# Layer 1's modulation vectors computed on VectorE from transposed weight pieces, in feed-forward and in-projection stages, in place of matrix products inside attention

**Profile.** The page is one execution under the profiler, slowest core; times in us unless marked ns, Lnnn a source line. Parts: engine busy times, 40 slices in busy tenths (PEclk is TensorE's granted clock), DMA queues, the critical chain, the costliest instruction groups (busy, mean ns, idle before and its releaser), DMA issues.

```text
span 2486.4 us, 38095 instructions
## 1 busy us (share of the span) xinstructions
PE 2396.5 (96%) x14832; PEld 2041.9 (82%) x14832; DVE 1826.2 (73%) x2483; ACT 1494.0 (60%) x1960; POOL 27.5 (1%) x86
## 2 busy tenths in 40 slices
PE   8997999999999899999999999989999999999998
PEld 6875788888887688898888899788888888888886
DVE  5548766567565776676666657578898898898997
ACT  4246465465444666556665545666777777777775
POOL 0000000000000000010000001000000000000000
PEclk9999999999999999999999999999999999999999
DMA  8244345555543555554245545246998998999996
GB/s 338 102 153 196 152 161 187 187 186 188 188 165 138 221 186 186 186 179 153 86 149 190 186 169 196 71 151 240 373 358 340 371 360 343 364 362 350 359 359 252
DMA packets 81606, 564.55 MB, mean 227 GB/s; under 512 B 9296, under 2 KB 12640, under 8 KB 13600
## 3 DMA queue, kind: packets, MB, share of 16 engines
q1 hardware_dynamic: 80112, 559.97, 60.3%
q0 software_dynamic: 1328, 2.25, 0.3%
HBM read 559.97 MB, written 1.05 MB: 226 GB/s over the span
## 4 chain that ended last, share of the span: by engine, by line
PE 60%; DVE 4%; ACT 2%; issue 1%; DVEq 0%; ACTq 0%
PE psum L244 58%; DVE ring_lo L238 1%; ACT ring_hi L235 1%; PE psum L2422 1%; PE psum L731 1%; ACT Z L792 0%; ACT hT L784 0%; DVE xT L337 0%; DVE hT L398 0%; DVE hT L1483 0%; ACT Z L784 0%; DVE xT L665 0%; DVE Z L1460 0%; DVE Z L1461 0%; DVE xT L663 0%
## 5 line engine op out<-in xcount | busy, mean ns | idle before, releaser
L238 DVE TENSOR_TENSOR ring_lo<-ring,ring_hi 128x2048 fp32r<-128x2048 f32 x477 | 1092.2, 2291 | 272.7 <-ACT ring_hi L235 267.1
L235 ACT ACTIVATE ring_hi<-ring 128x2048 fp32r<-128x2048 f32 x477 | 912.2, 1914 | 332.4 <-PE psum L244 328.2
L244 PE MATMUL psum<-h_parts,ring_hi 128*128 128x512 f32 (+1 forms) x3184 | 860.1, 350 | 10.3 <-DVE h_parts L451 4.1
L244 PE MATMUL psum<-h_parts,ring_lo 128*128 128x256 f32 (+1 forms) x2464 | 601.0, 290 | 0.0
L244 PEld LDWEIGHTS psum<-h_parts,ring_hi 128*128 128x128 f32 x3184 | 514.9, 190 | 36.7 <-issue 12.4
L244 PE MATMUL psum<-ring_hi,h_parts 128*128 128x512 f32 (+1 forms) x1952 | 541.3, 364 | 1.7 <-DVE h_parts L449 0.8
L244 PEld LDWEIGHTS psum<-h_parts,ring_lo 128*128 128x128 f32 x2464 | 465.9, 189 | 72.2
L244 PEld LDWEIGHTS psum<-ring_hi,h_parts 128*128 128x128 f32 x1952 | 343.9, 189 | 53.8 <-DVE h_parts L449 1.2
L244 PE MATMUL psum<-ring_lo,h_parts 128*128 128x512 f32 (+1 forms) x976 | 352.2, 361 | 0.0
L244 PE MATMUL psum<-ring_hi,Zr 128*128 128x512 f32 x704 | 219.3, 393 | 0.0
L244 PEld LDWEIGHTS psum<-ring_lo,h_parts 128*128 128x128 f32 x976 | 184.2, 189 | 28.8
(11 more groups left out here) (296 smaller groups left out, 2109.7 us busy)
## 6 DMA issues: line engine op xcount, KB each, us to landing
ring<-in_stream SPq DMA_DIRECT2D x524, 1024.0 KB, 4.8
Z<-in_first_mods SPq DMA_DIRECT2D x5, 1024.0 KB, 16.8
cst<-in_constants SPq DMA_DIRECT2D x1, 1216.0 KB, 8.3
mixT<-mixT POOLq DMA_DIRECT2D x32, 35.5 KB, 4.3
xT<-in_xT SPq DMA_DIRECT2D x1, 1024.0 KB, 5.9
xT<-in_ctxT SPq DMA_DIRECT2D x1, 1024.0 KB, 8.2
xT<-in_memT POOLq DMA_DIRECT2D x1, 1024.0 KB, 6.2
out_y<-hT SPq DMA_DIRECT2D x2, 512.0 KB, 3.4
```

The lines of the kernel that those rows point to most:

```text
L235: e.activation(hi, raw, ACT.Copy).then_inc(sem("piece_rounded"), 1)
L238: e.tensor_tensor(lo, raw, hi.bitcast(F32), ALU.subtract).then_inc(sem("piece_split"), 1)
L244: ins = pe.matmul(*args, **kw)
```

**Starting point.**

| what | value |
| --- | --- |
| time, median of 3 runs | 2492.51 us (2490.2 to 2493.1) |
| span of the profiled execution | 2486.4 us |
| TensorE products busy | 2396.5 us (96%) |
| TensorE weight loads busy | 2041.9 us (82%) |
| VectorE busy | 1826.2 us (73%) |
| ScalarE busy | 1494.0 us (60%) |
| stream pieces loaded | 524 of 1024.0 KB |
| DMA, mean over the span | 227 GB/s |

**Reference program.**

```python
def layer(x, ctx, mod_x, mod_c, ...):
    sh1, sc1, gt1, sh2, sc2, gt2 = jnp.split(mod_x[:, None, :], N_MOD, axis=-1)
    csh1, csc1, cgt1, csh2, csc2, cgt2 = jnp.split(mod_c, N_MOD, axis=-1)
    hx = rmsnorm(x, g1) * (1 + sc1) + sh1
    hc = rmsnorm(ctx, g1) * (1 + csc1) + csh1
    # both @ w_in, split into convolution, attention and linear-attention parts
    ...
    x = x + gt1 * (jnp.concatenate([conv_x, attn_x, gla_x], axis=-1) @ w_out)
    x = x + gt2 * swiglu(rmsnorm(x, g2) * (1 + sc2) + sh2, w_up, w_down)
    if ctx_out:                      # layer 0 only
        ...
        ctx = ctx + cgt1 * (jnp.concatenate([conv_c, attn_c, gla_c], axis=-1) @ w_out)
        ctx = ctx + cgt2 * swiglu(rmsnorm(ctx, g2) * (1 + csc2) + csh2, w_up, w_down)
    return x, ctx

def first_block(x, c, ctx, c_ctx, w_mod, b_mod, ...):
    for l in range(DEPTH):           # DEPTH = 2, D_MODEL = 1024, N_MOD = 6
        mod_x = jax.nn.silu(c) @ w_mod[l] + b_mod[l]        # 1 x 1024 @ 1024 x 6144
        mod_c = jax.nn.silu(c_ctx) @ w_mod[l] + b_mod[l]
        x, ctx = layer(x, ctx, mod_x, mod_c, ...)
    return rmsnorm(x, final_norm_g)
# a second block of two layers follows on the result: mLSTM, a convolution and forgetting attention,
# cross-attention, a dense feed-forward, and in its last layer eight experts
```

**Modification.** All 24 pieces of layer 1's modulation are stored transposed ("turned"): a piece holds 256 output values as two halves, output value on the partition and 1,024 inputs along the row. VectorE reads a half, multiplies it with the condition vector copied to all partitions, sums along the row, adds the bias and writes one column of the modulation table, all with one `tensor_tensor_reduce`. Pieces 0 to 7 (norm 1 shift and scale) are used for x and for the context, with four instructions each, in layer 0's context feed-forward. Pieces 8 to 15 take two each in its x feed-forward, pieces 16 to 19 in layer 1's in-projection, and pieces 20 to 23 in layer 1's feed-forward. VectorE signals `mod_taken`; when TensorE comes to such a place in the stream it waits for that signal and counts the slot as used. Two small loads bring the broadcast condition rows, which ScalarE passes through Silu. The mod products, row copies, column products and additions for layer 1 are gone from both attentions. Some semaphores are merged. The diff is cut to its core; the other places that set `stream["release"]` count in the same way.

```diff
@@ -83,19 +83,44 @@
 N_FIRST = CONST["pair"][1]
-WINDOWS = (MOD_PIECES, 2 * MOD_PIECES - EARLY - MOD_PIECES)
+LATE_MODS = MOD_PIECES
 IN_SPLITS = 11
 CONV_AT = 7
 TAPS = 31
 FIRST_SPLITS = (IN_SPLITS, 2 * IN_SPLITS + 4 + 2 * FFN_PIECES)
+FFN_AT = (IN_SPLITS + 4, IN_SPLITS + 4 + FFN_PIECES, FIRST_SPLITS[1] + 4)
+def turned_after():
+    both = [FFN_AT[0] + f for f in (4, 14, 17, 20, 24, 26, 28, 30)]
+    one = ([FFN_AT[1] + f for f in (16, 18, 20, 23, 25, 27, 29, 31)]
+           + [FIRST_SPLITS[1] - IN_SPLITS + f for f in (2, 4, 6, 8)] + [FFN_AT[2] + f for f in (3, 13, 15, 21)])
+    return {s: p for p, s in enumerate(both + one)}
 def stream_kinds():
-    return (["mod"] * (EARLY - IN_Z) + ["split"] * FIRST_SPLITS[0] + ["mod"] * WINDOWS[0]
-            + ["split"] * (FIRST_SPLITS[1] - FIRST_SPLITS[0]) + ["mod"] * WINDOWS[1]
-            + ["split"] * (4 + FFN_PIECES + 1 + CONV_AT) + ["conv"]
-            + ["split"] * (13 - CONV_AT + 13 + FFN_PIECES + CONV_AT) + ["conv"])
+    after = turned_after()
+    plain = (["mod"] * (EARLY - IN_Z) + ["split"] * FIRST_SPLITS[0] + ["mod"] * (LATE_MODS - EARLY)
+             + ["split"] * (FIRST_SPLITS[1] - FIRST_SPLITS[0])
+             + ["split"] * (4 + FFN_PIECES + 1 + CONV_AT) + ["conv"]
+             + ["split"] * (13 - CONV_AT + 13 + FFN_PIECES + CONV_AT) + ["conv"])
+    kinds, s = [], 0
+    for kind in plain:
+        kinds.append(kind)
+        if kind == "split":
+            if s in after:
+                kinds.append("turned")
+            s += 1
+    return kinds
+def turned_places():
+    return [n for n, kind in enumerate(stream_kinds()) if kind == "turned"]
 def split_place(s):
...
@@ -202,12 +227,21 @@
         n_pieces = A["stream"].shape[0]
-        stream = {"n": EARLY - IN_Z, "s": 0, "release": False}
+        stream = {"n": EARLY - IN_Z, "s": 0, "release": 0}
+        turned_at = turned_places()
         splits, wanted, passed = {}, {}, {}
         LOOP = 2 * FFN_PIECES
+        def pass_turned(pe):
+            if stream["n"] in turned_at:
+                pe.wait_ge(sem("mod_taken"), turned_at.index(stream["n"]) + 1)
+                stream["n"] += 1
+                stream["release"] += 1
         def piece_slot(pe, it=0):
+            pass_turned(pe)
             n, s = stream["n"], stream["s"]
             stream["n"] += 1
             stream["s"] += 1
...
@@ -246,7 +280,7 @@
-                stream["release"] = False
+                stream["release"] -= 1
...
@@ -278,7 +312,7 @@
-                    stream["release"] = True
+                    stream["release"] += 1
...
@@ -1002,8 +1036,65 @@
                     link(dve, ins)
-        IN_HEADS = (range(EARLY, 2 * EARLY), range(MOD_PIECES + EARLY, MOD_PIECES + EARLY + 4))
-        IN_LEVELS = (range(IN_HEADS[0].stop, MOD_PIECES + EARLY), range(IN_HEADS[1].stop, 2 * MOD_PIECES))
+        IN_HEADS = (range(EARLY, 2 * EARLY), ())
+        IN_LEVELS = (range(IN_HEADS[0].stop, LATE_MODS), ())
+        c_row = keys[:, :, :].rearrange("p a b -> p (a b)")
+        context_row = tok[:, 0:D]
+        def act_condition_rows(act, f):
+            if f == 1:
+                act.wait_ge(sem("side_in"), 32)
+                act.activation(context_row, context_row, ACT.Silu)
+                act.activation(c_row, c_row, ACT.Silu).then_inc(sem("c_ready"), 1)
+        def turned_products(p):
+            return [(u, s) for u in range(2) for s in ((1, 0) if p < 8 else (0,))]
+        def dve_turned_mod(dve, p, first, end, spare=None):
+            n = turned_at[p]
+            if p == 0 and first == 0:
+                dve.wait_ge(sem("c_ready"), 2)
+            if first == 0:
+                dve.wait_ge(sem(f"piece_in_{n % SLOTS}"), 16 * (n // SLOTS + 1))
+            todo = turned_products(p)
+            for u, s in todo[first:end]:
+                w = ring[:, n % SLOTS, u * D:(u + 1) * D]
+                j = 2 * p + u
+                ins = dve.tensor_tensor_reduce(spare if s else w, w, context_row if s else c_row, 1.0,
+                                               v("b_mod", 1, j, j + 1), ALU.mult, ALU.add, modT[:, 1, j, s:s + 1])
+                if s:
+                    link(dve, ins)
+            if end >= len(todo):
+                ins.then_inc(sem("mod_taken"), 1)
+        ups_spare = psum[:, 6:8, :].rearrange("p b n -> p (b n)")
+        downs_spare = mixflat[:, 1024:2048]
+        BOTH_AT = {2: (0, 0, 2), 3: (0, 2, 4), 12: (1, 0, 2), 13: (1, 2, 4), 14: (2, 0, 1), 15: (2, 1, 2), 16: (2, 2, 4),
+                   17: (3, 0, 1), 18: (3, 1, 2), 19: (3, 2, 4),
+                   **{22 + 2 * i + h: (4 + i, 2 * h, 2 * h + 2) for i in range(4) for h in range(2)}}
+        ONE_AT = {**{14 + 2 * i + h: (8 + i, h, h + 1) for i in range(3) for h in range(2)},
+                  **{21 + 2 * i + h: (11 + i, h, h + 1) for i in range(5) for h in range(2)}}
+        IN_AT = {2 + 4 * i + 2 * h: (16 + i, h, h + 1) for i in range(4) for h in range(2)}
+        LAST_AT = {f + h: (20 + i, h, h + 1) for i, f in enumerate((1, 11, 13, 19)) for h in range(2)}
+        def dve_turned_step(dve, at, f, spare=None):
+            if f in at:
+                dve_turned_mod(dve, *at[f], spare)
+        def dve_norm_gains(dve, i, name, n):
+            lo = 8 + 24 * i
+            link(dve, dve.scalar_tensor_tensor(a1[:, 1, i, :, 0:n], modT[:, 1, lo:lo + 8, 0:n], 1.0,
+                                               v(name, 1).unsqueeze(2).to_broadcast([P, KT, n]), ALU.add, ALU.mult))
+        def dve_x_mods(dve, f):
+            if f == 0:
+                dve.wait_ge(sem("mod_taken"), 8)
+                dve_norm_gains(dve, 0, "norm1", 2)
+            dve_turned_step(dve, ONE_AT, f)
         def pe_first(pe):
             pe.wait_ge(sem("c_cleared"), 1)
...
@@ -1084,7 +1175,7 @@
-                if i == n + 2:
+                if n and i == n + 2:
@@ -1093,7 +1184,7 @@
-                if i == len(IN_HEADS[layer]):
+                if layer == 0 and i == len(IN_HEADS[layer]):
@@ -1356,7 +1447,8 @@
-            pe_columns_of(pe, layer, 1)
+            if layer == 0:
+                pe_columns_of(pe, layer, 1)
@@ -1397,7 +1489,7 @@
-                if l == 6:
+                if l == 6 and layer == 0:
@@ -1489,13 +1581,13 @@
-            await_next(dve, "mod_columns", 2)
-            dve_mod_take(dve, 0, heads.start, heads.start, heads.stop)
-                dve_mod_take(dve, 1, levels.start, levels.start, MOD_PIECES)
-                dve_mod_take(dve, 1, levels.start, MOD_PIECES, levels.stop)
+                await_next(dve, "mod_columns", 2)
+                dve_mod_take(dve, 0, heads.start, heads.start, heads.stop)
+                dve_mod_take(dve, 1, levels.start, levels.start, levels.stop)
-                dve_mod_take(dve, 1, levels.start, levels.start, levels.stop)
+                dve.wait_ge(sem("mod_taken"), 20)
+                dve_norm_gains(dve, 1, "norm2", 1)
...
@@ -2606,9 +2698,9 @@
-            if stream["release"]:
+            while stream["release"]:
-                stream["release"] = False
+                stream["release"] -= 1
@@ -2847,7 +2939,7 @@
-                    act_ffn(act, 0, 0, between=lambda f: act_context_step(act, f))
+                    act_ffn(act, 0, 0, between=lambda f: (act_condition_rows(act, f), act_context_step(act, f)))
@@ -2923,8 +3015,8 @@
-                take_products(dve, "dve", b1_groups(layer), B1_WHO, lambda g: (later(g), steps(g)), FIRST_SPLITS[layer],
-                              IN_BANKS)
+                take_products(dve, "dve", b1_groups(layer), B1_WHO, lambda g: (later(g), steps(g), dve_turned_step(dve, IN_AT, g) if layer else None),
+                              FIRST_SPLITS[layer], IN_BANKS)
@@ -2935,7 +3027,9 @@
-                    dve_ffn(dve, 0, 0, lambda q: gate_gain(0, 1)(q, 0), KT, between=lambda f: dve_context_step(dve, f))
+                    dve_ffn(dve, 0, 0, lambda q: gate_gain(0, 1)(q, 0), KT,
+                            between=lambda f: (dve_context_step(dve, f), dve_turned_step(dve, BOTH_AT, f, ups_spare) if f < FT else None),
+                            down_step=lambda j: dve_turned_step(dve, BOTH_AT, FT + j, downs_spare))
@@ -2943,10 +3037,14 @@
-                    dve_ffn(dve, 1, T, lambda q: gate_gain(0, 1)(q, 1), between=lambda f: dve_x_norm(dve, f))
+                    dve_ffn(dve, 1, T, lambda q: gate_gain(0, 1)(q, 1),
+                            between=lambda f: (dve_x_norm(dve, f), dve_x_mods(dve, f) if f < FT else None),
+                            down_step=lambda j: dve_turned_step(dve, ONE_AT, FT + j))
-                    dve_ffn(dve, 2, 0, lambda q: gate_gain(1, 1)(q, 0), gained=True, between=lambda f: dve_mem_norm(dve, f),
-                            down_step=lambda j: dve_split_mem(dve, 0, (j - 1,)) if 1 <= j <= KT else None)
+                    dve_ffn(dve, 2, 0, lambda q: gate_gain(1, 1)(q, 0), gained=True,
+                            between=lambda f: (dve_mem_norm(dve, f), dve_turned_step(dve, LAST_AT, f)),
```

(35 more changed lines are left out.)

**Forecast.** It took TensorE as the bound in layer 0's feed-forwards and VectorE in layer 1's levels; savings of 1.5 us, half of 4 us and 1 us made 4.5 us, against under 1 us of stalls: 2488.5 us, range 2481 to 2495.

**Outcome.** The kernel now needs 1.1% more time.

With the change the kernel takes 2517.3 us (median of 4 runs, 2515.39 to 2520.2) against 2491.36 us before (4 runs, 2489.49 to 2493.1). The ratio is 1.0109, 95% interval 1.0097 to 1.012: slower by 26 us. The profiled execution has a span of 2518.4 us (2486.4 us before). These two lie further apart than the medians, as the one is among the longest executions of the changed kernel and the other among the shortest of the kernel before.

What follows compares the result with a forecast made beforehand.

Steps and rivals of the forecast that it cites:

- VectorE has 9 us free in 30, so the sums fit: Layer 0's feed-forwards: 79 us of added VectorE work, spread over three feed-forwards and an in-projection, was expected to fit.
- Under 1 us of stalls: Three feed-forwards and an in-projection: under 1 us lost where two added instructions fall in one up-projection step.
- The instruction's price: VectorE: 1.23 us for a two-operand instruction on 128x1024, so 79 us for the 64 added.
- 4.5 us gained in attention: Both layers: removing 24 pieces of products, with closing work and earlier-loaded weights, was to save 4.5 us.
- 1 us was hoped for: Closing copies, column products, additions, and weight pieces loaded ahead of the out-projection: perhaps 1 us more gained.
- 1.5 us for them and layer 0's together: Layer 1's levels (12 pieces) and layer 0's 8 pieces: products fill gaps, so removal saves 1.5 us in all.
- 2 us for the pieces between softmax pairs: 4 pieces among the softmax pairs: TensorE busy 12.88 of 15 us, so half of their 4 us counted as saved.
- The other side: Steps with two extra instructions: late splits and signal, 0.5 us in some 20 steps, 2498 us; slower by over 0.2%: 0.18.

**Why the prediction was wrong.**

**The main cause.** The prediction was 4 us faster, and the kernel became 26 us slower, since the new instructions (called sums here) were put where TensorE depends on VectorE from step to step. Of the 26.9 us that the stages with sums lost in the traces, 13.1 us went in layer 1's in-projection and 13.8 us in the three feed-forwards (8.1, 1.7 and 4.0). With all sums shortened from 1,024 to 8 columns and everything else kept, the feed-forwards lost 0.3 us. With the four turned (transposed) weight pieces of the in-projection placed one or two weight pieces later in the stream and their sums short, that stage lost 0.2 us.

**"VectorE has 9 us free in 30, so the sums fit": the step that failed.** The prediction read VectorE's free time off a stretch of 30 us and allowed under 1 us of stalls in all. The instruction's price was nearly right, 1.36 us with its accumulator read where a product of the same shape gave 1.23 us. The slack was an average over a stretch, and TensorE depends on each step. A step of the up-projection took 5.57 us, of which 9 free us in 30 leave 1.7 us (an estimate), and two sums need 2.7. With two sums a step took 6.46 us, and TensorE, which starts on a weight split within 0.1 us of its end there, waited 1.0 to 1.4 us at each of four such places in the context feed-forward. VectorE was busy for 26.16 of 30 us there, below full, and TensorE fell from 30.00 to 28.37 us. The order within the step hardly matters: with the weight split put before the sums the kernel took 1.0104 of the time before, against 1.0109, and the wait in these steps moved from the split to the signal that VectorE gives when it has taken a piece.

**"Under 1 us of stalls" in all, with the in-projection not looked at by itself.** In that stage VectorE and ScalarE hand each other tiles and rounded weights in turns. A turn took 6.19 us before, 7.39 us with one sum in it and 6.33 us with a short one. VectorE had idle time of 1.98 us in each turn, but it was latency of that chain and not room. TensorE had to wait for a piece whose two sums are made in two successive turns; it came to that place as the first began, and stood still for 8.54 us. With the pieces two or one places later and all sums kept, the stage lost 5.6 instead of 13.1 us; with the sums short and the places kept, 7.9; with both, 0.2. So about 5 us were the sums' time in the chain and about 7.5 us the early place of TensorE's wait, the low clock that followed it included.

**The clock behind the gap.** In the gap of 8.54 us, with TensorE idle, the granted clock fell to the half, 1.2 GHz, and it stayed there for the first 5.6 us of work behind it, where three products took 0.64 us instead of 0.36: some 2.5 us of the 13.1, an estimate from these numbers. With the pieces placed later and no wait for the signal left, the half-clock time in the stage was 3.4 us instead of 10.2. The Trainium skill, TensorE: Matmul & The Clock Gate, section "HAM oscillation — how this bites in real kernels", says that a long wait of TensorE makes the clock gate throttle and that the next work starts cold. The trace agrees: from 730 to 734 us TensorE made nothing and the granted clock was 0.50.

**"4.5 us gained in attention": nothing was gained.** Layer 1's attention took 1.9 us more, its out-projection 38.8 us as before, where 1 us was hoped for, and layer 0's levels 42.8 us against 42.5. The prediction had seen that the levels go at VectorE's pace and counted only 1.5 us for them and layer 0's together. It counted 2 us for the pieces between softmax pairs by a busy share of 12.88 of 15 us, which says that TensorE had work and not that others waited for it. With 16 pieces' worth of useless products put back in the same places the attention was 2.4 us longer than before, within about half a microsecond of 1.9, and layer 1's levels took 24.1 us, exactly as before the change. So in the levels the products had been free. That they were free between the softmax pairs too is likely but not shown, since no run has the products gone and the clock whole.

**The lower clock in attention is mostly a sign, and a small cost.** The change raised the half-clock time of that stage from 3.4 to 27.3 us. Layer 1's levels took 24.9 us with 19.0 us of it, and 24.1 us with the whole clock, before the change and with the useless products. In two other runs they took 25.5 and 25.7 us with 23.9 and 25.7 us of half clock. The Trainium skill, TensorE: Matmul & The Clock Gate, section "Terms", estimates the penalty as the throttled time times the share of pulses lost. By that rule 27.3 us at half would cost some 13.7 us, an estimate; here the whole stage grew by under 2 us, since VectorE, busy for 23.02 of 26 us in the levels, set the pace. Over the whole stage the clock's price stays open: in two runs with 41 us of half clock it was 4.2 and 4.9 us longer than before, but with 27.3 us it was 1.9, 1.8 and 0.2 us in three.

**The other side was named, and underpriced.** The prediction's way to a slower kernel was that weight splits and the taken-piece signal come late, 0.5 us in each of some 20 steps, 2498 us. The mechanism was this one. Its size was not: waits of 1.0 to 1.4 us in four steps with two sums, a few of about 1 us elsewhere, and one of 8.54 us where the piece was awaited too early.

**What to carry to other kernels.**

Before moving work to an engine with free time, compare its work in one step, the longest there will be, with the pace of the engine that depends on it (here 1.7 us free in a step, and 2.7 us of new work); an average over a stage hides the step that overruns, and idle time inside a handshake of two engines is not room. A signal that the bounding engine must pass in order belongs several steps behind the work that gives it. Work on the bounding engine is worth removing only in a stage where that engine sets the end.

**What was not expected of the hardware.**

With TensorE at half clock for 27.3 us of a stage of 114 us, the stage was under 2 us longer, and giving the clock back with useless products gave 0.8 us in the levels and nothing to the kernel. A `tensor_tensor_reduce` of 8 columns still took 0.22 us where 1,024 took 1.28 us. A stretch of 53.5 us near the kernel's start, which the change doesn't touch, took 2.4 to 2.8 us longer in three of seven traces made after the kernel before's, always with 6.8 us at the half clock.
